# Later refills of a weight ring, a state read and written on ScalarE's queue, and a reordered opening in a two-layer trunk

**Trace summary.** One profiled execution on the slowest core, in us unless ns is written; L12 is line 12 of the kernel. 1 busy time (PEld: TensorE's weight loads), 2 busy tenths in 40 slices (PEclk: granted clock), 3 DMA queues, 4 the chain that ended last, 5 costly groups with the idle time before them and its releaser, 6 DMA issues. The chain is left out here.

```text
span 2796.9 us, 48095 instructions
## 1 busy us (share of the span) xinstructions
PE 2448.1 (88%) x20558; PEld 2006.6 (72%) x20559; DVE 948.5 (34%) x1682; ACT 715.5 (26%) x1156; POOL 286.0 (10%) x454
## 2 busy tenths in 40 slices
PE   5999668979799999979996799775989999999992
PEld 4555458868799999945555688765987444999992
DVE  1633226653522222227413466431121000232125
ACT  1142232242422122131412422332121000232124
POOL 3400002211200000100000121012011000111102
PEclk8999879999999999989997899986999999999996
DMA  8122340023323223131222400312765232999793
GB/s 213 53 61 60 81 128 6 3 62 91 92 78 87 61 76 98 46 83 53 60 60 65 122 6 3 84 38 106 211 197 148 75 92 58 272 271 267 224 241 118
DMA packets 535287, 290.46 MB, mean 104 GB/s; under 512 B 22226, under 2 KB 528436, under 8 KB 535091
## 3 DMA queue, kind: packets, MB, share of 16 engines
q1 hardware_dynamic: 519280, 265.32, 35.2%
q0 software_dynamic: 15520, 22.11, 2.4%
q10 hardware_dynamic: 291, 0.10, 0.0%
HBM read 289.56 MB, written 29.36 MB: 114 GB/s over the span
## 5 line engine op out<-in xcount | busy, mean ns | idle before, releaser
L2586 PE MATMUL psum<-h_after,ring 128*128 128x128 f32 (+3 forms) x2816 | 481.7, 335 | 12.5 <-ACT h_after L2653 5.8
L2586 PEld LDWEIGHTS psum<-h_after,ring 128*128 128x128 f32 x2816 | 395.5, 195 | 98.6 <-issue 96.9
L2602 PE MATMUL psum<-u_closing,ring 128*128 128x128 f32 (+3 forms) x1408 | 236.6, 331 | 0.8 <-DMA ring<-in_moe_w_down_dram 0.8
L768 PE MATMUL psum<-h_after,ring 128*128 128x512 f32 (+1 forms) x832 | 228.3, 437 | 7.6 <-PEq L595 7.6
L768 PE MATMUL psum<-h_first,ring 128*128 128x512 f32 (+1 forms) x832 | 228.1, 437 | 5.0 <-PEq L595 5.0
L2602 PEld LDWEIGHTS psum<-u_closing,ring 128*128 128x128 f32 x1408 | 193.6, 191 | 43.0 <-issue 42.8
L2734 DVE TENSOR_TENSOR u_closing<-work_closing,psum 128x640 f32<-128x640 f32 x88 | 72.3, 822 | 406.2 <-PE psum L2586 403.4
L768 PEld LDWEIGHTS psum<-h_after,ring 128*128 128x128 f32 x832 | 126.9, 192 | 108.7 <-issue 108.2
L768 PEld LDWEIGHTS psum<-h_first,ring 128*128 128x128 f32 x832 | 126.7, 192 | 106.0 <-issue 105.5
L1974 PE MATMUL psum<-ffn_trunk_high,ffn_weights_high 128*128 128x320 f32 x704 | 162.4, 312 | 9.6 <-DVE ffn_trunk_low L2375 9.5
L1974 PE MATMUL psum<-ffn_trunk_low,ffn_weights_high 128*128 128x320 f32 x704 | 161.2, 311 | 0.0
(11 more groups left out here) (569 smaller groups left out, 3670.6 us busy)
## 6 DMA issues: line engine op xcount, KB each, us to landing
ring<-in_w_ada_dram SPq DMA_DIRECT2D x96, 512.0 KB, 5.4
ring<-in_moe_w_gate_dram SPq DMA_DIRECT2D x88, 512.0 KB, 5.0
ring<-in_moe_w_up_dram SPq DMA_DIRECT2D x88, 512.0 KB, 5.0
ring<-in_moe_w_down_dram SPq DMA_DIRECT2D x64, 704.0 KB, 7.3
ring<-in_w_in_dram SPq DMA_DIRECT2D x52, 512.0 KB, 3.8
ring<-in_ffn_w_gate_dram SPq DMA_DIRECT2D x22, 512.0 KB, 3.8
ring<-in_ffn_w_up_dram SPq DMA_DIRECT2D x22, 512.0 KB, 3.8
ring<-in_ffn_w_down_dram SPq DMA_DIRECT2D x16, 704.0 KB, 4.4
```

The source lines that it names most:

```text
L768: ins = nc.tensor.matmul(psum[0:m, n % 4, c0:c1], w[:, k, :], h[:, k, c0:c1], start=(k == 0), stop=(k == KD - 1))
L2586: ins = nc.tensor.matmul(psum[:, i % 4, c0:c1], w[:, k, :], h[:, k, c0:c1], start=(k == 0), stop=(k == KD - 1))
L2602: ins = nc.tensor.matmul(psum[:, m % 4, c0:c1], w[:, k, :], hidden[k][:, c0:c1], start=(k == 0), stop=(k == FT - 1))
```

**Starting point.**

- median of 3 runs: 2796.71 us (2792.39 to 2796.8)
- the profiled execution's own time: 2798.65 us
- its span: 2796.9 us
- granted TensorE clock, mean: 0.93
- PE busy (share): 2448.1 us (88%)
- DVE busy: 948.5 us (34%)
- ACT busy: 715.5 us (26%)
- late products, L533, PE idle before: 56.2 us, of that 37.4 us until a block of `w_ada` landed

**Computes.**

```python
def _layer(x, mod, p, ffn, s0_gla, s0_gdn, latent):
    sh1, sc1, g1, sh2, sc2, g2 = jnp.split(mod, 6, axis=-1)
    m, st_gla, st_gdn = _mixer(x * (1 + sc1) + sh1, p, s0_gla, s0_gdn, latent)   # conv, GLA, gated DeltaNet, short conv
    x = _layer_norm(ALPHA * x + g1 * m, p['ln1_g'], p['ln1_b'])
    f = ffn(x * (1 + sc2) + sh2)
    x = _layer_norm(ALPHA * x + g2 * f, p['ln2_g'], p['ln2_b'])
    return x, st_gla, st_gdn
...
    for l in range(DEPTH):                                   # DEPTH = 2, D = 1024
        ...
        mod_ctx = (jax.nn.silu(c_ctx) @ w_ada[l] + b_ada[l])[None, None, :]    # 128 context tokens
        mod_lat = (jax.nn.silu(c) @ w_ada[l] + b_ada[l])[:, None, :]           # 512 latent tokens
        y_p, s_gla, s_gdn = _layer(y_p, mod_ctx, p, ffn, zero_gla, zero_gdn, False)
        ...
        y_s, _, _ = _layer(y_s, mod_lat, p, ffn, state_gla[:, l].astype(f32), state_gdn[:, l].astype(f32), True)
```

**Modification.**

- The opening is one stage. SyncE's queue loads the conditioning vectors first, then two blocks, layer 0's small parameter rows, six more blocks, and only then the tokens; TensorE computes the conditioning and the first two groups before it transposes the tokens.
- Each of the four blocks of an early group is summed over the whole contraction in a group of 32 output rows of its own, so that one matmul turns a group, and not four.
- The refill after a stage's last late group is issued at the start of a later stage (`load_rest`).
- One of the two late groups of the states stage moves to the turns stage, at its start.
- The GLA state is read and written on ScalarE's queue, and its landing is waited for a stage later.
- The first late group of gdn's first stage comes before that stage's `head_sum` products.

```diff
-        LATE_PLAN = (("mixing", 0, dict(states=2, gla_norm=2, gdn=2, gdn_norm=2)),
+        LATE_PLAN = (("mixing", 0, dict(turns=1, states=1, gla_norm=2, gdn=2, gdn_norm=2)),
                      ("closing1", 0, dict(closing1=2)), ("closing2", 0, dict(closing2=2)),
-                     ("mixing", 1, dict(states=2, gla_norm=2, gdn=2, gdn_norm=2)))
+                     ("mixing", 1, dict(turns=1, states=1, gla_norm=2, gdn=2, gdn_norm=2)))
...
             def load(self, sp, l, name):
-                for g in self.place(l, name):
-                    for n in range(late_base[g], late_base[g] + PER):
-                        if n + RING < len(flat):
-                            load_block(sp, n + RING)
+                self.load_rest(sp)
+                *now, last = self.place(l, name)
+                for g in now:
+                    self.refill(sp, g)
+                self.unfilled = [last]
+
+            def load_rest(self, sp):
+                for g in self.unfilled:
+                    self.refill(sp, g)
+                self.unfilled = []
+
+            def refill(self, sp, g):
+                for n in range(late_base[g], late_base[g] + PER):
+                    if n + RING < len(flat):
+                        load_block(sp, n + RING)
...
 the early groups, products and turn:
-                        q = k % 4
-                        ins = nc.tensor.matmul(o[q * CG:(q + 1) * CG, i * P:(i + 1) * P], cond[:, k, :], w[:, k, :],
-                                               start=(k < 4), stop=(k >= 4), skip_group_check=True)
+                        ins = nc.tensor.matmul(bank(g % 2)[i * CG:(i + 1) * CG, 0:P], cond[:, k, :], w[:, k, :],
+                                               start=(k == 0), stop=(k == KD - 1), skip_group_check=True)
...
-                for i in range(PER):
-                    ins = nc.tensor.matmul(self.banks[g % 2][:, 2 * i:2 * i + 2], self.rows[g % 2][:, i * P:(i + 1) * P],
-                                           group_sum[:], start=True, stop=True)
+                nc.tensor.matmul(bank(g % 2)[:, 256:256 + 2 * PER], ada_rows[:, g % 2, :],
+                                 ident[:].rearrange("p (i c) -> p i c", c=CG)[:, :, 0:2], start=True, stop=True)\
...
 the opening, SyncE and TensorE:
+                    sp.dma_start(c_rows[0:KD, :], a["c_ctx"].rearrange("(k p) -> k p", p=P)).then_inc(c_in.sem, c_in.up(16))
...
+                    for n in range(2):
+                        load_block(sp, n)
+                    for l in range(0, DEPTH, 2):
+                        for dst, src in parameter_rows(l):
+                            sp.dma_start(dst, src).then_inc(stage_in.sem, stage_in.up(16))
+                    for n in range(2, 8):
+                        load_block(sp, n)
+                    sp.dma_start(x_rows[0], a["x_prompt"][0]).then_inc(x_in.sem, x_in.up(16))
...
+                    load_ahead(sp, "ada", 2)
...
+                    early.products(pe, 0)
...
+                    early.turn(pe, 0)
+                    early.products(pe, 1)
+                    early.turn(pe, 1)
+                    pe.wait_ge(x_in.sem, x_in.at(x_in.n))
+                    for t in range(TT):
...
+                    for g in range(2, early.groups):
                         early.products(pe, g)
-                        if g >= 1:
+                        if g >= 3:
                             early.turn(pe, g - 1)
...
 gla, the turns stage:
+                    late.load(sp, l, "turns")
+
                 @block.tensor
                 def _(pe):
+                    late.products(pe, ahead)
...
 gla, the states stage:
                     for z, j in PAIRS:
-                        sp.dma_start(S[:, z, j, orders[z][1][0], :],
...
                     late.load(sp, l, "states")
-                    sp.wait_ge(states.sem, states.at(4 + 4 * NCH - 4))
+
+                @block.scalar
+                def _(act):
                     for z, j in PAIRS:
-                        sp.dma_start(out["gla"][0, l, z, 2 * j:2 * j + 2].rearrange("h d e -> (h d) e"),
-                                     final[:, z, j, :]).then_inc(state_out.sem, state_out.up(16))
-                    sp.wait_ge(state_out.sem, state_out.at(64))
+                        act.dma_start(S[:, z, j, orders[z][1][0], :],
...
+                    late.keep(act, later)
+                    act.wait_ge(states.sem, states.at(4 + 4 * NCH - 4))
                     for z, j in PAIRS:
+                        act.dma_start(out["gla"][0, l, z, 2 * j:2 * j + 2].rearrange("h d e -> (h d) e"),
+                                      final[:, z, j, :]).then_inc(state_out.sem, state_out.up(16))
...
 gla, the attention stage, SyncE:
+                    late.load_rest(sp)
+                    sp.wait_ge(state_out.sem, state_out.at(64))
...
 gdn, its first stage, TensorE:
+                    late.products(pe, here[0])
                     for i in range(2 * J):
                         pe.wait_ge(norm_scalar_step.sem, norm_scalar_step.at(i + 1))
+                        if i == 2:
+                            pe.wait_ge(late.kept.sem, late.kept.at(here[0] + 1))
...
-                    for i, group in enumerate(here):
-                        pe.wait_ge(norm_scalar_step.sem, norm_scalar_step.at(8 + i))
-                        late.products(pe, group)
+                    pe.wait_ge(norm_scalar_step.sem, norm_scalar_step.at(8 + 1))
+                    late.products(pe, here[1])
...
 further calls of load_rest, ahead of the stage's own loads: the input projection, gdn's second stage,
 the output projection, the feed-forward part
+                    late.load_rest(sp)
```

More of the change, by code:

```diff
@@ L368, in constants @@
             built(nc.gpsimd.tensor_copy(ident_half[:], ident[:]))
[L370 to L453, removed]
@@ L456, in trunk_kernel, with __init__ @@
-        class Modulations:
-            def __init__(self, l, blocks, base, count, rows, banks):
-                self.blocks, self.base, self.rows, self.banks = blocks, base, rows, banks
+        class EarlyModulations:
+            def __init__(self):
+                self.base, count = parts["ada"]
                 self.groups = count // PER
-                self.kept, self.turned, self.added = (sem(f"ada_{n}_{l}") for n in ("kept", "turned", "added"))
-                self.multiplied = sem(f"ada_multiplied_{l}")
+                self.kept, self.turned, self.added = (sem(f"early_{n}") for n in ("kept", "turned", "added"))
@@ L586, in load_small, with start, parameter_rows @@
                     .then_inc(landed.sem, landed.up(16))
-        def small_weights(l):
-            x_turned, x_kept = sem("x_turned", l), sem("x_kept", l)
-            wide_rows = wide[:].rearrange("p a t -> p (a t)")
-            early = Modulations(f"early_{l}", ada_blocks[:EARLY] if l == 0 else [], *(parts["ada"] if l == 0 else (0, 0)),
-                                rows=[wide_rows[:, 0:512], wide_rows[:, 512:1024]], banks=[bank(0), bank(1)])
+        def start():
+            stage_in, stage_in_odd = sem("stage_loaded"), sem("stage_of_odd_layers_loaded")
+            c_in = sem("start_c_loaded")
+            ident_built, memsets = sem("start_ident_built"), sem("start_memsets")
+            c_turned, cond_built = sem("start_c_turned"), sem("start_cond_built")
+            turned, copied = sem("start_turned"), sem("start_copied")
+            x_turned, x_kept = sem("x_turned"), sem("x_kept")
+            stage = wide[:, :, 0:P]
+            early = EarlyModulations()
+            def parameter_rows(l):
+                for rows, at, half in ((rows_a, at_a, 0), (rows_b, at_b, 1)):
+                    for n, count in rows:
+                        w = a[n][l]
+                        if len(w.shape) == 2:
+                            w = w.rearrange("a b -> (a b)")
+                        src = w.rearrange("(k p) -> k p", p=P)
+                        yield stage[at[n]:at[n] + count, 2 * l + half, :], src
             with nc.Block() as block:
@@ new lines, in _ @@
+                    pool.wait_ge(ident_built.sem, ident_built.n)
+                    nc.gpsimd.affine_select(out=ident[:], in_=ident[:], compare_op=ALU.not_equal, fill=1.0,
+                                            base=0, pattern=[[-1, P]], channel_multiplier=1)\
+                        .then_inc(ident_built.sem, ident_built.up())
+                    nc.gpsimd.memset(cond[:], 0.0).then_inc(memsets.sem, memsets.up())
+                    nc.gpsimd.memset(w_lr[:], 0.0).then_inc(memsets.sem, memsets.up())
@@ L606, in _ @@
+                    nc.gpsimd.memset(eps_col[:, 0:1], EPS)
+                    nc.gpsimd.memset(eps_col[:, 1:2], 1e-6)
+                    for l in range(1, DEPTH, 2):
+                        for dst, src in parameter_rows(l):
+                            pool.dma_start(dst, src).then_inc(stage_in_odd.sem, stage_in_odd.up(16))
+                    pool.wait_ge(memsets.sem, memsets.n)
+                    load_small(pool, 0)
```

(93 more changed lines are left out.)

62 lines of the change are left out of this document (20 added, 42 removed).

**Estimate beforehand.** Bounds: in the opening the transfer of sixteen blocks and x, in late stages the barrier waiting for SyncE. Terms -8 - 11 - 14 + 4 = -29 us gave 2768 us, range 2755 to 2784.

**After the run.** Faster: a run takes 1.3% less time than it did.

The changed kernel takes 2760.76 us (median of 4 runs, 2756.32 to 2763.45), the one before 2796.76 us (2792.39 to 2797.13). The ratio is 0.9873, 95% interval 0.9856 to 0.9890: 36 us, or 1.3%, faster. The profiled executions differ by 36.97 us of span; what follows finds those.

A forecast was written before the change was run, and what follows sets the result against it.

The forecast's parts named there:

- The states stage: GLA scan stage, two layers: with refill and landing out, the scan sets its end; about -11 us after turns' give-back.
- The other late stages: gla_norm, gdn, gdn_norm in two layers and two closings: deferral takes about 2 us from each, -14 us; against it +4.
- the term for what the deferral costs: gdn's first group waits for two blocks issued at that stage's start, and streams after the closings start later: +4 us.
- The opening: Start of kernel: last block lands at 43 to 45 us, shorter turns save 2; first projection starts near 51, -8 us.
- the way to the other side: TensorE's in-order wait for late blocks outweighs the tails' savings, and late x cancels the opening's gain: about 2804 us; slower 0.04.

**Why the prediction came close, and which of its steps failed.**

The forecast was 2768 us, 29 us faster, with a range of 2755 to 2784; the kernel took 2760.76 us, 36 us faster. That the sum came near is in part luck: the opening gave 2.5 us where 8 were forecast, by the stage lengths the later refills cost more than they saved, and 10.5 us came from a part of the program that was not in the sum.

**The main causes of the 36 us.** Two are the largest. First, the stage of the GLA scan ("states") had to finish two groups of modulation products; SyncE issued their eight refills and only then the write of the state, and the stage ended when that write had landed. With one of the two groups moved into the stage before it, and nothing else changed, the kernel took 2778.19 us against 2798.28 us, and the stage fell from 25.4 to 17.1 us, the mean of the two layers. States and the stage before it give 15.1 us between the traces of these two kernels, whose spans differ by 24.5 us. In the whole change they give 11.8. Second, 10.5 us come from the last part of the program (routing, experts, last norm), which the change does not touch: 914.77 us before, 904.28 us after. Adding 26 idle transposes to the changed kernel's opening put it at 915.25 us again, and the kernel at 2773.21 us. What the last part gains goes with two stops of TensorE, in the second and in the seventh expert's turn, which the trace of the changed kernel does not have; for the seventh the length of TensorE's program decides, and why the second comes and goes stays open.

**The states stage, forecast -11 us for two layers net of the added products in turns.** Right in size: -13.53 us and +1.71 us, 11.82 us net. The mechanism, a scan that sets the stage's end once refill and landing are out of its way, is what the trace shows (attention starts 2.31 us after the scan's end, 12.92 us before the change). But which parts of the change did it was not seen. In layer 0, what follows the scan fell from 12.92 to 5.04 us with the moved group alone; the rest came with ScalarE's queue and the later wait for the landing. The deferral cost time here: the scan waited 8.41 us for the state behind the deferred refills, and 4.02 us where the refills were issued in their own stage. With the deferral kept, ScalarE's queue was no help: with the state back on SyncE's queue, ahead of the refills, the stage was 3.5 us shorter still. With the refills at once it may be: the stage was 14.44 us with the state on ScalarE's queue and 17.18 us in the kernel with the moved group alone, which has it on SyncE's and differs in the opening and in gdn too.

**The other late stages, forecast -14 + 4 = -10 us.** Between the two traces gla_norm, gdn's first stage and gdn_norm with the output projection together fell by 14.58 us, but the step that was to give it, refills issued a stage later, did not hold. It did shorten the ends of stages: 3.55 and 4.23 us in gla_norm, where 2 us were forecast for each of eight stages (16 us, of which 14 were counted). The two closings gave nothing: from layer 0's first closing to the end of its second, 536.93 us before and 536.72 us after. And the term for what the deferral costs, +4 us, was too small: with every refill issued in its own stage, states and gdn's first stage were 14.8 us shorter together and gla_norm and gdn_norm with the output projection 11.8 us longer. That kernel took 2753.52 us (2747.61 to 2760.90), so the deferral did not pay for itself. How much it costs is not settled by the medians, whose runs overlap with the changed kernel's; the stage lengths put it near 3 us. What gdn's first stage won came without it: 9.5 us over two layers against the kernel before, with refills at once in both. The forecast counted the move of that stage's first group ahead of `head_sum` as a cost; by the diff it is what is left to explain this gain, which no run of the move alone shows.

**The opening, forecast -8 us.** This step failed: the first projection started 2.50 us earlier, and 1.20 us of that was left when it ended. The forecast took the ring of six weight slots to stay in motion with two groups ahead of the tokens, so that the last block lands at 43 to 45 us. By the landings in the traces it came at 47.87 us, 1.43 us earlier than before (49.30). Two pauses stand out. SyncE issued fourteen small rows between the second block and the third (2.71 to 8.02 us), and the third landed 5.85 us after the second, where blocks in a stream land 1.80 us apart. And the ring stood full again: the tokens landed at 31.64 us, their transposes held TensorE until 39.36 us, and the slots for the last two blocks came free only with group 2 after that, so that the first of them landed 3.60 us after the block before it. Without both the last block would have landed near 42 us, an estimate from these gaps. Then the products, for which the forecast had no term: with sixteen neighbours in one group of output rows they took 88 ns each, TensorE had no wait in their 11.31 us, and the last ended 2.80 us after the last landing, 1.13 us before the change. That is a loss of 1.67 us. What the opening won for certain follows the products: the turns of the last two groups took 0.83 us against 3.58 us, 2.75 us where 2 were forecast. The three (-1.43, +1.67, -2.75) make the 2.5 us. Faster products alone did not help: with group 2 multiplied in 1.95 us, in an order that needs all four blocks of group 3 at once, the last blocks were awaited until 46.83 us and the projection began at 56.16 us against 56.43.

**Not in the forecast: the last part, -10.49 us.** Of it the seventh expert's turn has 5.8 us (84.9 us before, 79.1 us after), and 2.7 us lie between the starts of the first and the second expert's turns, where a stop of 6.25 us is gone. The transposes right behind that stop took 3.65 us at a granted clock of 0.50, and 1.94 us at 1.00 where it is missing. In the eight traces, one execution each, the last part took 914.77, 914.97 and 915.25 us with both stops, 904.57, 905.51 and 906.98 us with one of them, and 897.53 and 904.28 us with neither. The seventh's stop stands in all four kernels with the longer program of TensorE (20558 matmuls, or 20561 with the padding) and in none of the four with the shorter (20535). The second's does not go with the length: it stands at 5.91 us in the kernel with undeferred refills, which has TensorE's program as after, and is missing in the kernel with one group moved, which has the old opening. The padding brought both back (6.06 and 4.95 us), so its 10.97 us are not the seventh's alone.

What the forecast named as the way to the other side came half true: the deferral did not pay for itself, and the opening gained little. The moved group and the last part carried the time down all the same.

**To carry to other kernels.**

In a stage that ends with a barrier, look for what the queue's own engine still has to issue when the compute engines are done: an output that stands behind refills, which themselves wait for another group's data, ends the stage however short the work is. Ask of each part of such a change whether it is needed once the others are there; here the deferral and the other queue, each undone alone, were not. And before a gain in a long kernel is put down to an edit, look at the stretches that the edit does not touch: ten of the 36 us in one pair of traces came from there, and with a pad of idle instructions they were lost again.

**What the runs showed of the hardware.**

- TensorE can stand still in the middle of equal instructions with no semaphore to wait for: 4.02, 3.94, 4.28 and 4.95 us in the seventh expert's turn of four kernels, and not at all there in four others. Each expert's turn begins with a branch to one of several bodies, and the place of the stop moved by two transposes when the program ahead grew by three matmuls over that of the kernel before. The queue that the profile calls "q8 instruction" moved 2.64 MB in 161 packets before, 2.49 MB in 152 after, and 2.65 MB in 162 with the padding. One of its packets lies inside each of these four stops and ends 1.4 to 1.5 us before TensorE goes on (before the change at 2586.42 us, TensorE at 2587.95). Each of the five stops in the second expert's turn (5.75 to 6.25 us) holds two of them, and the three kernels without that stop have no packet of this queue for over 110 us around the place. In the four kernels without the seventh's stop a packet comes 2.3 to 2.9 us after that turn's start too, and TensorE works on. So the times fit a wait for the program's loading; that the stops are such waits is inferred, and what makes the second turn load in one kernel and not in another is not shown.
- The Trainium skill, page "Runtime: NRT & Kernel Launch", section "Instruction fetch mechanics", says that the program is fetched in blocks of 16 KiB and that a branch out of the window that is loaded waits for a fetch. The trace agrees on the size, 16.4 KB to a packet (2.64 MB / 161). On the wait it agrees in place with the stop of the second expert's turn, which stands right behind a branch; the seventh's comes six to eight transposes after one.
- Products that write 32 rows of PSUM cost less when neighbours write different groups of 32: 64 of them took 1.95 us in turn over four groups of rows (30 ns each), and 128 took 11.31 us with sixteen neighbours in one group (88 ns each), both at the full granted clock (1.00 in the windows).
- A small read on one queue landed late when another queue had just been given large loads: VectorE waited 8.41 us for the state with four blocks of 512 KB being issued on SyncE's queue at the same time, and 3.66 us where the read was issued ahead of them on that same queue.
